# Down projection and 16 of 22 value blocks as f32 products with the tokens fixed on both halves of the array

### What does this kernel compute?

```python
u = jnp.einsum('bsd,df->bsf', x, w_up[l])
u_gate, u_val = jnp.split(u, 2, axis=-1)
a = jax.nn.gelu(causal_depthwise_conv(u_gate, w_conv[l], b_conv[l]), approximate=False) * u_val
ffn = jnp.einsum('bsf,fd->bsd', a, w_down[l])
x = layer_norm(DEEPNORM_ALPHA * x + ffn, ln2_g[l], ln2_b[l])
```

### Which lines change?

- The splits of the down weights and of `a` go, and with them the high-part buffers for them. A down block is two f32 products: the 64 tokens of `a[f]` are fixed in the left half of the array while the block's first 512 columns move, and in the right half for the second 512. The result lies on 128 partitions (64 tokens x 2 halves of the width) x 512, in one bank.
- The values of groups 0 to 15 come as 16 "rows" blocks, each 128 rows of `w_up` x 1024 columns (8 groups), multiplied in the same way and summed over 8 blocks. ScalarE copies the sum to SBUF, and TensorE transposes it back by groups of 128 columns. The values of groups 16 to 21 go as before.
- Downs come 8 groups later instead of 4 for groups 0 to 8, then two per group with the lag falling to 2; GELU results and `a` have 10 slots each. The stream's order is TensorE's order.
- The last LayerNorm runs on 128 partitions x 512: statistics of each half, merged by two small products with constant matrices.
- The slots added late are 14 instead of 10 (12 over the tokens' buffers and the high parts, and 2).

```diff
+A_SLOTS = 10
+G_SLOTS = 10
+GROUP = 8
+N_ROWS = 2 * GROUP
+DOWNS = {f: [f - GROUP] for f in range(GROUP, 2 * GROUP)}
+DOWNS.update({16: [8, 9], 17: [10, 11], 18: [12, 13], 19: [14, 15], 20: [16, 17], 21: [18, 19]})
+ACTIVATES = {f: [f - GROUP] for f in range(GROUP, 2 * GROUP)}
+ACTIVATES.update({16: [8, 9, 10, 11], 17: [12, 13, 14, 15], 18: [16, 17], 19: [18], 20: [19], 21: [20, 21]})
...
+    FFN += [("gate", _f), ("rows" if _f < N_ROWS else "val", _f)] + [("down", _d) for _d in DOWNS.get(_f, ())]
+FFN += [("down", FB - 2), ("down", FB - 1)]
...
-X_SLOTS, H_SLOTS = 8, 2
+X_SLOTS, H_SLOTS = 12, 2
...
+            def rows_up(r):
+
+                n, k = N_UP["rows", r], r % GROUP
+                arrived(pe, n)
+                for e in range(2):
+                    last = product(bank(ROWS_BANK + r // GROUP)[rows_of(e), :], x1T[:, k, HALO:NQ],
+                                   raw(n)[:, 512 * e:512 * (e + 1)], k == 0, k == KB - 1)
+                last.then_inc(block_done, 1)
+
+            def turn_rows(g):
+
+                pe.wait_ge(rows_out, g + 1)
+                for i in range(GROUP // 2):
+                    for e in range(2):
+                        last = nc.tensor.transpose(turned_place(GROUP * g + 4 * e + i), row_values[rows_of(e), P * i:P * (i + 1)],
+                                                   ident[rows_of(e), rows_of(e)])
...
-            def down(f, halves=(0, 1)):
+            def down(f):
 
                 n = N_UP["down", f]
-                pe.wait_ge(a_split, f + 1)
-                split_ready(n)
-                for h in halves:
-                    cs = slice(512 * h, 512 * (h + 1))
-                    a = a_parts[:, f % A_SLOTS, :]
-                    product(bank(DOWN_BANK + h), a, hi_of(n, cs), start=f == 0)
-                    last = product(bank(DOWN_BANK + h), a, low(n)[:, cs], stop=f == FB - 1)
...
+                arrived(pe, n)
+                pe.wait_ge(act_ready, f + 1)
+                for e in range(2):
+                    last = product(bank(DOWN_BANK)[rows_of(e), :], a[:, f % A_SLOTS, :], raw(n)[:, 512 * e:512 * (e + 1)],
+                                   stop=f == FB - 1)
+                last.then_inc(block_done, 1)
...
+            pe.wait_ge(y_aggred, 1)
+            pe.wait_ge(halves_set, 4)
+            product(bank(STAT_BANK)[:, 0:2], half_sum[:], bn_mv[:], start=True, stop=True)
+            product(bank(STAT_BANK)[:, 2:3], half_diff[:], bn_mv[:, 0:1], start=False, stop=True).then_inc(y_met, 1)
...
-            for h in range(2):
-                if h == 0:
-                    act.wait_ge(down_half, 1)
-                else:
-                    used(act, N_BLOCKS - 1)
-                cs = slice(512 * h, 512 * (h + 1))
-                nc.scalar.activation(y_low[0:MAIN, cs], bank(DOWN_BANK + h)[MAIN:2 * MAIN, :], ACT.Copy).then_inc(low_done, 1)
...
+            used(dve, N_UP["down", FB - 1])
+            nc.vector.bn_stats(bn_parts[:], bank(DOWN_BANK)).then_inc(y_stated, 1)
...
+            nc.vector.scalar_tensor_tensor(y[:], y[:], s_r[:], ln_rows[:, 1, :], ALU.mult, ALU.add).then_inc(y_done, 1)
```

More of the change, by code:

```diff
@@ L76 @@
 N_FFN = len(ORDER)
-FFN, STREAM = [], []
+FFN = []
 for _f in range(FB):
[L80 to L85, removed]
+    FFN += [("gate", _f), ("rows" if _f < N_ROWS else "val", _f)] + [("down", _d) for _d in DOWNS.get(_f, ())]
+FFN += [("down", FB - 2), ("down", FB - 1)]
+N_UP = {block: N_FFN + i for i, block in enumerate(FFN)}
+N_BLOCKS = N_FFN + len(FFN)
 RING = 23
 IN_FLIGHT = 4
-X_SLOTS, H_SLOTS = 8, 2
+X_SLOTS, H_SLOTS = 12, 2
 SLOTS = RING + X_SLOTS + H_SLOTS
@@ L110 @@
 SLOT, PRIOR, ROUND = places()
-HI_SLOTS, LATE_HI_SLOTS = 4, 3
-POOL_DOWNS = (17, 19)
-SPLIT = list(range(KB)) + [N_F] + [n_key(u) for u in range(UNITS)] + [N_UP["down", f] for f in range(FB)]
+HI_SLOTS = 4
+SPLIT = list(range(KB)) + [N_F] + [n_key(u) for u in range(UNITS)]
 SPLIT_INDEX = {n: j for j, n in enumerate(SPLIT)}
[L116 to L136, removed]
 JOBS = []
@@ L145 @@
 JOB_OF_BLOCK = {(n_query if kind == "query" else n_gate)(i): j for j, (kind, i) in enumerate(JOBS) if kind != "mix"}
-PLAIN = [n for n in range(N_FFN) if n not in JOB_OF_BLOCK] + [N_UP[block] for block in FFN]
-PLAIN_INDEX = {n: i for i, n in enumerate(PLAIN)}
+PLAIN_INDEX = {n: i for i, n in enumerate(n for n in range(N_BLOCKS) if n not in JOB_OF_BLOCK)}
 COL_K = 0
@@ L177 @@
 START_FILL, NORM_FILL, FILL_BANK = 10, 15, 0
-GATE_BANK, VAL_BANK, DOWN_BANK = 0, 2, 4
+GATE_BANK, ROWS_BANK, DOWN_BANK, TURNED_BANK = 0, 2, 4, 6
+VAL_BANKS = (2, 3, 5, 6, 7, 2)
+STAT_BANK = 0
 def layer(nc, xT, x_own, x_rows, w_stream, cols, rows, ident_in, masks, out):
@@ L209, in layer @@
     x_lo = at("x_lo", [P, KB, SEQ], f32r, x_lo_at)
+    assert top == x_at + 4096 * X_SLOTS
     own = new("own", [P, KB, NQ])
@@ L246, in layer @@
     fx_nmax, fx_sum, fx_rec = new("fx_nmax", [P, 2]), new("fx_sum", [P, 2]), new("fx_rec", [P, 2])
-    ln_eps, eps_half = new("ln_eps", [P, 1]), new("eps_half", [P, 1])
-    bn_parts, bn_mv = new("bn_parts", [P, 2, 6]), new("bn_mv", [P, 2])
-    s_log, s_var, s_r0, s_nt, s_r = (new(n, [P, 1]) for n in ("s_log", "s_var", "s_r0", "s_nt", "s_r"))
+    ln_eps = new("ln_eps", [P, 1])
+    bn_parts, bn_mv = new("bn_parts", [P, 6]), new("bn_mv", [P, 2])
+    s_log, s_whole, s_var, s_r0, s_nt, s_r = (new(n, [P, 1]) for n in ("s_log", "s_whole", "s_var", "s_r0", "s_nt", "s_r"))
     warm = new("warm", [P, SEQ], bf16)
@@ L264, in layer @@
     r_rows = new("r_rows", [P, D_MODEL])
-    y_low = at("y_low", [P, D_MODEL], f32, rows_at)
+    row_values = at("row_values", [P, 512], f32, rows_at)
     x1T, bias_kept = new("x1T", [P, KB, NQ]), new("bias_kept", [P, KB, NQ])
@@ L268, in layer @@
     r_log, r_var, r_0, r_kept, r_nt, r_s = (new(n, [P, 1]) for n in ("r_log", "r_var", "r_0", "r_kept", "r_nt", "r_s"))
[L269 to L272, removed]
+    conv, gelu, a = (new(n, [P, slots, MAIN]) for n, slots in (("conv", 2), ("gelu", G_SLOTS), ("a", A_SLOTS)))
+    ln_rows, y = new("ln_rows", [P, 2, 512]), new("y", [P, 512])
+    half_sum, half_diff = new("half_sum", [P, P]), new("half_diff", [P, P])
+    y_mv = new("y_mv", [P, 4])
     assert top <= h_at
@@ L315, in layer @@
         cv_biased, cv_one, cv_done, gelu_done = sem("cv_biased"), sem("cv_one"), sem("cv_done"), sem("gelu_done")
[L316 to L321, removed]
+        act_ready, rows_out, rows_turned = sem("act_ready"), sem("rows_out"), [sem("rows_turned0"), sem("rows_turned1")]
+        y_stated, y_aggred, halves_set, y_met, y_merged = (
+            sem(n) for n in ("y_stated", "y_aggred", "halves_set", "y_met", "y_merged"))
+        s_summed, s_logged, s_rooted, s_vared, s_newton, s_scale = (
+            sem(n) for n in ("s_summed", "s_logged", "s_rooted", "s_vared", "s_newton", "s_scale"))
         y_gained, y_done = sem("y_gained"), sem("y_done")
@@ L421, in _ @@
         def _(pool):
-            for n in POOL_LOWS:
-                pool.wait_ge(hi_ready, SPLIT_INDEX[n] + 1)
+            for j, n in enumerate(SPLIT):
+                pool.wait_ge(hi_ready, j + 1)
                 if n == N_F:
-                    w = high_of(n)
+                    w = w_hi[:, j % HI_SLOTS, :]
                     nc.gpsimd.tensor_tensor(f_columns(w, 1), f_columns(raw(n), 1), plain(f_columns(w, 0)),
@@ L552, in _ @@
                 act.wait_ge(cv_done, f + 1)
[L553 to L560, removed]
-            table(SET_LN_EXP)
-            for h in range(2):
-                if h == 0:
-                    act.wait_ge(down_half, 1)
-                else:
-                    used(act, N_BLOCKS - 1)
-                cs = slice(512 * h, 512 * (h + 1))
-                nc.scalar.activation(y_low[0:MAIN, cs], bank(DOWN_BANK + h)[MAIN:2 * MAIN, :], ACT.Copy).then_inc(low_done, 1)
-            act.wait_ge(y_aggred, 1)
-            nc.scalar.activation(s_log[0:MAIN], bn_mv[0:MAIN, 1:2], ACT.Ln, bias=ln_eps[0:MAIN]).then_inc(s_logged, 1)
+                if f >= G_SLOTS:
+                    act.wait_ge(act_ready, f - G_SLOTS + 1)
+                nc.scalar.activation(gelu[:, f % G_SLOTS, :], conv[:, f % 2, :], ACT.Gelu).then_inc(gelu_done, 1)
+                if f in (GROUP - 1, N_ROWS - 1):
+                    used(act, N_UP["rows", f])
+                    if f > GROUP:
+                        act.wait_ge(rows_turned[0], 1)
+                        act.wait_ge(rows_turned[1], 1)
+                    nc.scalar.activation(row_values[:], bank(ROWS_BANK + f // GROUP), ACT.Copy).then_inc(rows_out, 1)
+            table(SET_LN_EXP)
+            act.wait_ge(s_summed, 1)
+            nc.scalar.activation(s_log[:], s_whole[:], ACT.Ln, bias=ln_eps[:]).then_inc(s_logged, 1)
             act.wait_ge(s_logged, 1)
-            nc.scalar.activation(s_r0[0:MAIN], s_log[0:MAIN], ACT.Exp, scale=-0.5).then_inc(s_rooted, 1)
-            nc.scalar.activation(s_var[0:MAIN], bn_mv[0:MAIN, 1:2], ACT.Identity, bias=eps_half[0:MAIN],
```

(105 more changed lines are left out.)

94 lines of the change are left out of this document (36 added, 58 removed).

### What did one profiled run look like?

How to read it: one execution, slowest core, us unless ns; L and a number is a source line. 1 busy time by engine, 2 the same in 40 slices (tenths; PEclk the granted TensorE clock), 3 DMA queues, 4 the chain that set the end, 5 groups by cost and what they waited for, 6 DMA issues and landing times.

```text
span 269.0 us, 7596 instructions; the slowest of 8 cores (261.9 to 269.0 us)
## 1 busy us (share of the span) xinstructions
PE 242.7 (90%) x3224; PEld 189.3 (70%) x3225; DVE 174.0 (65%) x366; ACT 111.3 (41%) x173; POOL 46.1 (17%) x23
## 2 busy tenths in 40 slices
PE   8899999998999999999998799894999969999650
PEld 3788888886777888887787633394977758888430
DVE  1429911678879889887688820753466763776675
ACT  3456212133672475455247600222244442454731
POOL 0659914500024007002000000000000000000600
PEclk9999999999999999999999889998899998999997
DMA  5999999999997666958497999999999999995001
GB/s 130 295 354 310 327 342 316 296 330 277 306 294 219 222 211 193 257 205 244 169 282 211 301 291 304 293 304 309 309 311 310 290 325 321 319 294 199 0 2 40
DMA packets 20169, 69.35 MB, mean 258 GB/s; under 512 B 2273, under 2 KB 2529, under 8 KB 20135
## 3 DMA queue, kind: packets, MB, share of 16 engines
q1 hardware_dynamic: 20135, 68.86, 82.4%
HBM read 68.58 MB, written 0.26 MB: 256 GB/s over the span
## 4 chain that ended last, share of the span: by engine, by line
PE 77%; DVE 12%; issue 5%; ACT 3%; DMA 2%; SPq 0%; DVEq 0%; ACTq 0%
PE ps L867 74%; DMA ring<-w_stream_in 2%; PE ps L1009 2%; DVE sb_t L719 1%; DVE ring_lo L803 1%; DVE a_parts L818 1%; DVE k_parts L686 1%; DVE r_parts L774 1%; DVE bn_parts L845 1%; DVE k_sums L630 1%; DVE y L843 0%; DVE r_rows L771 0%; DVE sb_t L722 0%; DVE sb_z L697 0%; DVE f_low L622 0%
## 5 line engine op out<-in xcount | busy, mean ns | idle before, releaser
L430 POOL TENSOR_TENSOR ring_lo<-ring,w_hi 128x1024 fp32r<-128x1024 f32 x17 | 42.1, 2492 | 206.3 <-ACT w_hi L449 198.9
L867 PEld LDWEIGHTS ps<-x1T,ring 128*64 128x64 f32 x960 | 30.9, 139 | 11.2 <-issue 11.2
L867 PE MATMUL ps<-x1T,ring 128*64 128x66 f32 (+1 forms) x960 | 33.1, 226 | 6.3 <-issue 6.2
L449 ACT ACTIVATE w_hi<-ring 128x1024 fp32r<-128x1024 f32 x24 | 25.0, 1051 | 21.5 <-PE ps L867 15.3
L867 PE MATMUL ps<-x_hi,w_hi 128*128 128x512 f32 x72 | 29.0, 403 | 0.0
L867 PE MATMUL ps<-x_lo,w_hi 128*128 128x512 f32 x72 | 28.2, 391 | 0.0
L867 PE MATMUL ps<-own,ring 128*64 128x66 f32 x768 | 25.6, 222 | 0.0
L867 PEld LDWEIGHTS ps<-own,ring 128*64 128x64 f32 x768 | 23.9, 137 | 1.7 <-issue 1.6
L583 DVE TENSOR_TENSOR x_lo<-x_raw,x_hi 128x512 fp32r<-128x512 f32 x8 | 16.3, 2061 | 13.5 <-ACT x_hi L454 13.4
L867 PE MATMUL ps<-x_hi,ring_lo 128*128 128x512 f32 x64 | 24.9, 389 | 0.0
L828 DVE SCALAR_TENSOR_TENSOR conv<-ps,col,conv 128x64 f32<-128x64 f32 x44 | 12.5, 284 | 18.9 <-ACT conv L548 17.7
(11 more groups left out here) (129 smaller groups left out, 397.8 us busy)
## 6 DMA issues: line engine op xcount, KB each, us to landing
ring<-w_stream_in SPq DMA_DIRECT2D x102, 512.0 KB, 7.2
ring_x<-w_stream_in SPq DMA_DIRECT2D x16, 512.0 KB, 6.8
x_raw<-xT_in SPq DMA_DIRECT2D x8, 256.0 KB, 10.5
ring_h<-w_stream_in SPq DMA_DIRECT2D x4, 512.0 KB, 6.4
ring<-w_stream_in SPq DMA_DIRECT2D x2, 256.0 KB, 4.3
vb_row<-rows_in SPq DMA_DIRECT2D x1, 512.0 KB, 9.6
ln_rows<-rows_in SPq DMA_DIRECT2D x2, 256.0 KB, 8.3
own<-x_own_in SPq DMA_DIRECT2D x1, 264.0 KB, 14.6
```

The lines of the kernel that those rows point to most:

```text
L430: nc.gpsimd.tensor_tensor(low(n), raw(n), plain(high_of(n)), ALU.subtract).then_inc(lo_ready, 1)
L449: nc.scalar.activation(high_of(n), raw(n), ACT.Copy).then_inc(hi_ready, 1)
L867: return nc.tensor.matmul(out_, lhs, rhs, start=start, stop=stop, skip_group_check=True)
```

### How long did it take before?

| | us |
|---|---|
| time, median of 3 | 271.39 (270.66 to 271.59) |
| the profiled execution: own time | 270.85 |
| its span, slowest core (all: 261.9 to 269.0) | 269.0 |
| TensorE busy | 242.7 |
| VectorE, ScalarE, GpSimd busy | 174.0, 111.3, 46.1 |
| HBM read | 68.58 MB |

### What was predicted before the run?

The weight load, until about 246 us, was taken as the bound: TensorE's 68 us from about 176 reach 244, the last down ends near 248.5, 7.8 of tail give span 256.3, plus 1.9 makes 258.2 us, range 253.5 to 263.5.

### Faster or slower?

The kernel now needs 4.9% less time.

| | before | after |
|---|---|---|
| time, median of 4 | 271.02 (270.23 to 271.59) | 257.82 (256.90 to 258.28) |
| the profiled execution: own time | 270.85 | 256.90 |
| its span, slowest core | 269.0 | 255.0 (core 5; all 250.8 to 255.0) |
| TensorE, VectorE, ScalarE busy | 242.7, 174.0, 111.3 | 232.2, 136.8, 90.2 |

The ratio is 0.9506 (95% interval 0.9472 to 0.9540): faster by 13.2 us. 258.2 us was forecast. In some executions of a kernel the cores of one die show a lower clock and take some per cent longer; the times and ratios in this text leave those out.

A forecast was written before the change was run, and what follows sets the result against it.

The forecast's parts named there:

- The load bounds the kernel after: Feed-forward blocks: the weight load fills the DMA until about 246 us; TensorE gets to 244 and meets it.
- The halves of the array at once: Down and row blocks: both halves run together, so a block takes 0.9 us, or 1.3 with a short product behind.
- strongest rival: Halves don't overlap: a down stays at 1.8 us, 16 row blocks cost 0.9 us more each; 275 us; slower 0.05.
- The slots: Weight stream's late slots: four more bring little where the DMA is already full.
- The tail: From TensorE's last down to the end: 7.8 us instead of 9.4, with one statistic of 0.69 instead of two.
- Why TensorE was behind before: Kernel before: TensorE runs behind the load, up block 0.88 us, down 1.7, computing until 259.6, 13 us after the last bytes.
- The row blocks: Value blocks of the first 16 groups: each costs the same as a down, 0.9 us or 1.3.

The follow-up runs named there:

- whole columns: Kernel before without the low-part down products, each value-block product fixing all 128 weight columns at once: seven cores span 266.8 to 270.5 us, against 263.4 to 265.3 with halves.

### Why was the prediction right, and the step of it that missed?

**The main cause.** The kernel went from 271.02 to 257.82 us because TensorE now finishes 1.1 us behind the last weight block, where the chain left it 11.6 us behind (13 by the prediction, which had the load end at 246 us). The load itself is as before: 68.58 MB, the DMA full from about 148 us to past 245 us. The profiles part the gain of 14.0 us in the span into four. About 8 us are the last blocks' convolution and split: 9.2 us from the last gate block to the end of the chain's products before, against the one down block of 1.1 us after. 2.4 us are the last gate block, which ended at 250.4 us with the last block landed at 248.0. 1.5 us are this landing, 248.0 before and 246.5 after. It differs from core to core, 241.6 to 248.4 us before and 242.3 to 246.5 after, so no cause can be given for these 1.5 us. 2.0 us are the tail (9.4 to 7.3).

**The load bounds the kernel after: right, and shown.** With 5.8 MB fewer weights to load the changed kernel took 253.3 us instead of 257.8, waited for no transfer any more, and ended on TensorE's own work, at 241.8 us; the forecast had TensorE reach 244. A second test says nothing on it: with one product instead of two in 33 blocks the kernel took 258.9 us, but the blocks took as long as with two.

**The halves of the array at once: right, and shown.** The forecast took 0.9 to 1.3 us for a down or row block and named as its strongest rival that the halves don't overlap at 512 columns (275 us). A block cost 0.86 to 0.91 us. With both products sent to one half the kernel took 275.5 us. One product in a block took as long as two in the two halves. That the rival's 275 us was met is partly chance: it let a down block stay at 1.8 us, and a down block rose from 1.13 to 1.72.

**The slots: right.** With 10 late slots instead of 14 it took 258.4 us.

**The tail: right.** 7.8 us were forecast, 7.3 measured; the one statistic of 128 x 512 took 0.71 us, and the two small products that merge the halves 0.62.

**Why TensorE was behind before: this step missed.** The prediction put the whole distance down to TensorE running behind the load, by the array's time of its blocks (0.88 us for an up block, 1.7 for a down). It said that the splits and their waits leave the path, but gave them no time of their own in the kernel before. But 22 groups of 2 x 0.88 + 1.7 us are 76 us, from 176 us that is 252, not 259.6: its own numbers didn't fill the time. The down block was mis-sized as well. The 0.41 us is how long one product lasts; the next starts after 0.23, and a down block cost 1.13 us. An up block cost 0.99 to 1.03. So 22 groups took 69 us of the array's time. What filled the rest:

- The last blocks' convolution and split, 9.2 us in one chain after the last gate block.
- TensorE's supply of instructions. A column block is 64 recorded instructions (products and weight loads) for about 1 us. In the kernel before TensorE stood still for 3 to 6 us in all on each core, after multiples of 251 recorded instructions, each time with a 16 KB instruction packet that starts 2.2 to 3.3 us ahead of the stop's end.
- The clock. On the slowest core the granted clock was at half, 1.2 GHz, for 3.4 us behind each of the two longest stops.

Two runs set time against instructions. Taking 10 us of down products but only 88 instructions away brought 1.6 us, as the stops grew to 10 to 12 us. Taking 9 us of value products and 704 instructions away brought 6.0 us, with no stops. The Trainium skill ("Runtime: NRT & Kernel Launch", section "Instruction fetch mechanics") has instructions refilled in blocks of 256, and this spacing agrees.

**The row blocks.** The prediction saw in them only blocks that cost as much as a column block, or more. In fact much of the change hangs on them: with all values as columns, and the f32 downs and the new norm kept, it took 264.0 and 266.9 us (ratio 0.981 against 0.951), with 11 to 14 us of stops. A row block costs little less of the array's time than a column block (0.86 to 0.91 us against 0.93); the 868 fewer recorded instructions of TensorE are what set the two apart in the trace. The forecast came out near the measurement because its prices for the kernel after were near, and because the kernel after hardly has the stops (0 to 1.1 us), which the forecast left out without knowing of them. That part was luck.

**What stays open.** That the stops are the fetch of the next page rests on their spacing, on the packets and on the two cuts. Cutting instructions at equal time of the array was not done cleanly in one kernel: 128 weight columns fixed at once took 0.125 us for an instruction instead of 0.073 for two halves. How fast pages would come beside an idle DMA wasn't tried. The run without row blocks also activates its values earlier and in other banks; its trace shows no wait on those. No run took the old split away and left all else, so the 8 us at the end rest on the two traces.

### What carries over to other kernels?

Count instructions as well as array time: where TensorE works in many short products beside a full weight stream, look in the timeline for stops "on issue" at equal counts of instructions, and turn the products so that long operands move and few are fixed. When one resource is at its bound (here the load, to 246 us), ask what still stands behind its last byte: the splits of the last blocks and the norm were 21 us here before and are 8.5 now, and that is worth more than the busy time of any engine. If a sum of block times doesn't fill the stretch that it is to explain, something else is in it. Take what a block costs from start to start in the timeline: the mean length of one instruction overstates it where instructions overlap (0.41 us against 0.23 here). And before a run that removes work is read, look whether the work is gone.

### What did the hardware show that I had not expected?

- TensorE's instructions came about 251 recorded ones per 5.6 to 7.8 us while the DMA share was about 1.0 (half of the down products left out), that is 22 to 31 ns for each; a column block asks for 64 in 0.93 to 1.03 us, 15 to 16 ns. An estimate from these numbers with about 25 ns: three blocks of the kernel before (136 recorded instructions) need 3.4 us of supply against 3.15 us of the array, and with half of the down products left out (132) 3.3 against 2.7. In the kernel after (80, in the ninth to the sixteenth group) it is 2.0 against 2.7, and with half of the value products (104) 2.6 against 2.7. The stops are there where the first is larger.
- One stop, among the first behind the start of the feed-forward part, lasted 3.6 us on the slowest core of the kernel before and 4.8 us with all values as columns, longer than all later ones of that core.
- A rounding of 128 x 64 values on VectorE took 2.1 us instead of 0.2 where it began beside a GpSimd subtraction, and ended with it, on all eight cores of the kernel before.
- With whole columns and TensorE busy without a break from 174.7 us on, one core of eight (span 283.1 us against 266.8 to 270.5) had its granted clock at half, 1.2 GHz, from 176.4 to 207.1 us; these are its windows, the columns as above:

```profile
176.00:190.00 14.00, 14.00 (x117) 13.45 (x114) 2.81 (x12) 1.98 (x6) 0.00 (x0) 0.51 0.99 303
190.00:212.00 22.00, 22.00 (x207) 20.36 (x207) 7.17 (x19) 5.22 (x10) 0.00 (x0) 0.61 0.90 266
```
